# An encoder block on eight cores: straightened own segment with 256-column convolution taps, score tiles of 128 rows for the maxima, key copies on GpSimd

**Profile.** One profiled execution on the slowest core, in us unless ns is written; L12 is line 12 of the kernel. 1 busy time (PEld: TensorE's weight loads), 2 busy tenths in 40 slices (PEclk: granted clock), 3 DMA queues, 4 the chain that ended last, 5 costly groups with the idle time before them and its releaser, 6 DMA issues.

```text
span 731.5 us, 11090 instructions; the slowest of 8 cores (711.7 to 731.5 us)
## 1 busy us (share of the span) xinstructions
PE 610.2 (83%) x4194; PEld 558.3 (76%) x4194; DVE 518.4 (71%) x842; ACT 379.0 (52%) x776; POOL 197.5 (27%) x107
## 2 busy tenths in 40 slices
PE   0698197899589899976899998986988889999993
PEld 0498186869588676766799998976988889999992
DVE  1467646648965586599978888068899999985334
ACT  4752536534666344355598834454554554655420
POOL 0005600000022464489500033223444535110002
PEclk9999588989899699768699998987999999999997
DMA  8985940607214344354100034412665556545521
GB/s 252 297 270 149 310 172 1 230 0 234 113 59 146 142 174 173 126 167 119 50 2 2 2 115 131 159 57 77 211 189 177 185 174 199 173 145 172 174 87 58
DMA packets 28567, 103.71 MB, mean 142 GB/s; under 512 B 3937, under 2 KB 4706, under 8 KB 27106
## 3 DMA queue, kind: packets, MB, share of 16 engines
q1 hardware_dynamic: 28514, 103.00, 43.5%
HBM read 101.94 MB, written 1.05 MB: 141 GB/s over the span
## 4 chain that ended last, share of the span: by engine, by line
PE 44%; DVE 35%; issue 8%; ACT 7%; DMA 6%; SPq 1%; DVEq 0%; ACTq 0%
PE ps L94 11%; PE ps L95 9%; PE ps L96 9%; DVE w_lo L345 6%; DMA x_pair<-in_x_pairs 4%; DVE ff_lo L1141 4%; PE ps L1338 3%; DVE conv_b L1131 3%; ACT w_hi L342 2%; DVE p_lo L1040 2%; DVE conv_b L1137 2%; PE ps L1406 2%; DVE conv_a L1131 2%; PE ps L1408 2%; PE ps L1407 2%
## 5 line engine op out<-in xcount | busy, mean ns | idle before, releaser
L94 PE MATMUL ps<-h_hi,w_hi 128*128 128x260 f32 x480 | 148.0, 308 | 19.3 <-DVE w_lo L345 10.5
L345 POOL TENSOR_TENSOR w_lo<-w_st,w_hi 128x1024 fp32r<-128x1024 f32 x27 | 68.9, 2551 | 326.5 <-ACT w_hi L342 326.5
L345 DVE TENSOR_TENSOR w_lo<-w_st,w_hi 128x1024 fp32r<-128x1024 f32 x79 | 103.4, 1320 | 63.2 <-ACT w_hi L342 62.9
L95 PE MATMUL ps<-h_lo,w_hi 128*128 128x260 f32 x480 | 139.9, 291 | 0.0
L96 PE MATMUL ps<-h_hi,w_lo 128*128 128x260 f32 x480 | 139.4, 290 | 0.0
L94 PEld LDWEIGHTS ps<-h_hi,w_hi 128*128 128x128 f32 x480 | 94.2, 196 | 40.7 <-issue 23.9
L342 ACT ACTIVATE w_hi<-w_st 128x1024 fp32r<-128x1024 f32 x106 | 110.5, 1050 | 10.5 <-DMA w_st<-in_w_stream 10.4
L95 PEld LDWEIGHTS ps<-h_lo,w_hi 128*128 128x128 f32 x480 | 94.8, 198 | 0.0
L96 PEld LDWEIGHTS ps<-h_hi,w_lo 128*128 128x128 f32 x480 | 94.8, 198 | 0.0
L1040 DVE TENSOR_TENSOR p_lo<-p_f,p_hi 128x260 fp32r<-128x260 f32 x128 | 78.0, 633 | 8.7 <-ACT p_hi L696 7.9
L709 ACT ACTIVATE p_f<-ps 128x260 f32<-128x260 f32 x128 | 49.8, 393 | 25.7 <-PE ps L1391 22.1
(11 more groups left out here) (217 smaller groups left out, 1591.5 us busy)
## 6 DMA issues: line engine op xcount, KB each, us to landing
w_st<-in_w_stream SPq DMA_DIRECT2D x106, 512.0 KB, 3.6
ada_st<-in_w_ada SPq DMA_DIRECT2D x28, 512.0 KB, 4.4
x_pair<-in_x_pairs SPq DMA_DIRECT2D x8, 1024.0 KB, 12.0
xt_st<-in_x_t SPq DMA_DIRECT2D x16, 512.0 KB, 5.3
ada_early<-in_w_ada SPq DMA_DIRECT2D x12, 512.0 KB, 8.9
ada_late<-in_w_ada SPq DMA_DIRECT2D x8, 512.0 KB, 4.7
pos<-in_pos SPq DMA_DIRECT2D x1, 1056.0 KB
x_own<-in_x_own SPq DMA_DIRECT2D x1, 1040.0 KB, 14.6
```

The source lines that it names most:

```text
L94: pe.matmul(out, w_hi, x_hi, start=first, stop=False)
L95: pe.matmul(out, w_hi, x_lo, start=False, stop=False)
L345: self.engine.tensor_tensor(w_lo[u][:], w_st[u][:], w_hi[u][:], ALU.subtract)\
```

**Timings so far.**

| what | before |
|---|---|
| median of 3 runs | 732.38 us (729.56 to 739.18) |
| profiled execution | 733.31 us, span of its slowest core 731.5 us |
| spans of the cores | 711.7 to 731.5 us, granted clocks 0.904 to 0.931 |
| TensorE matmul busy | 610.2 us (83%) |
| VectorE busy | 518.4 us (71%) |
| ScalarE busy | 379.0 us (52%) |
| GpSimd busy | 197.5 us (27%) |
| chain that ended last, by engine | PE 44%, DVE 35%, issue 8%, ACT 7%, DMA 6% |

**Task.**

```python
mod = (silu(c) @ w_ada + b_ada)                    # six parts of 1024: "ada"
shift1, scale1, gate1, shift2, scale2, gate2 = split(mod, 6)
h = rms_norm(x, mix_pre_g) * (1 + scale1) + shift1
z = h @ w_in                                       # q, k, v, f, gates g_a and g_f
q, k = rope(rms_norm(q)), rope(rms_norm(k))        # 8 query heads, 2 key heads of 64
y_attn = softmax(q @ k.T / 8) @ v @ w_attn_branch
y_four = real(fft2(f)) @ w_fourier_branch
y = (g_a * y_attn + g_f * y_four) @ w_out
x = x + gate1 * rms_norm(y, mix_post_g)

h = rms_norm(x, ffn_pre_g) * (1 + scale2) + shift2
u = conv3(h @ w_up, conv_w) + conv_b               # 5632 channels; width 3 over positions
a, b = split(u, 2)
y = (gelu(a) * b) @ w_down
x = x + gate2 * rms_norm(y, ffn_post_g)
```

**Modification.** The second segment of a core's tokens is now in rising order, and the Fourier step that makes its columns reads its table backwards to match. Each outer tap is thus one VectorE instruction over both segments (256 columns), where it was two of 128. The up projection uses six PSUM banks instead of four, and its first four blocks are taken together: for each of the eight input chunks, TensorE does the three matmuls of all four blocks.

GpSimd gives up all its work from the second normalisation on (weight remainders, late modulation rows, a third of the normalised channels, a third of the output); VectorE takes it over, the modulation rows with one instruction each where GpSimd used two, and the normalisations in passes over two or four channel chunks. The lower half of the keys is copied (`k2`) by GpSimd in four pieces over four gate blocks, where VectorE did it in eight pieces in one. The units contract over all 128 rows of `q1` (the rounded query twice) and `k1` (rounded key and its remainder), where they took the first 64.

```diff
+U_BANKS, U_FIRST = 6, 4
...
 def lo_on_pool(n):
 
-    return (W_G <= n < W_UP and n % 2 == 1) or (W_UP <= n < W_DN and n % 4 == 3)
+    return W_G <= n < W_UP and n % 2 == 1
...
+        elif n >= N_LATE:
+            engine.wait_ge(s_adv, KD + n - N_LATE + 1)
...
+            if j == UNITS_FROM:
+                pool.wait_ge(s_qT, 4 * len(QT))
+                pool.wait_ge(s_k1, NPAIR)
+            if 0 <= j - UNITS_FROM < NPAIR // 2:
+                cols = slice(4 * P * (j - UNITS_FROM), 4 * P * (j - UNITS_FROM + 1))
+                pool.tensor_copy(k2[0:HD, :, cols], k1[0:HD, :, cols]).then_inc(s_k2, 1)
...
         low.upto(W_UP + 1)
-        for k in range(KD):
-            if on_pool(k):
-                post1(pool, k, s_x1p)
-        pool.wait_ge(s_rs3, 2)
-        for k in range(KD):
-            if on_pool(k):
-                normed(pool, k, s_hnp)
-        for i in range(2 * NP):
-            low.upto(W_UP + i + AHEAD)
-            if i % 4 == 3 and i // 4 < KD:
-                ada(N_LATE + i // 4)
-        low.upto(NW)
-        for k in range(KD):
-            if on_pool(k):
-                post2(pool, k, s_op)
...
-            act.wait_ge(s_x1p if on_pool(k) else s_x1, 2 * pool_before(k, on_pool(k)) + 2)
-            act.activation(y2_sq[:, k, :], x1[:, k, :], ACT.Square).then_inc(s_x1q, 1)
+        for k in range(0, KD, 2):
+            act.wait_ge(s_x1, 2 + k // 2 + 1)
+            act.activation(y2_sq[:, k:k + 2, :], x1[:, k:k + 2, :], ACT.Square).then_inc(s_x1q, 1)
...
+        def ada_late_part(n):
+            k, (u, filled) = n % KD, ada_slot(n)
+            acc, c = ada_acc(PARTS - 1), c_act[:, k:k + 1]
+            dve.wait_ge(s_ast[u], 16 * filled)
+            if k == 0:
+                dve.tensor_scalar(acc[:], ada_st(n)[:], c, None, ALU.mult).then_inc(s_adv, 1)
+            else:
+                dve.wait_ge(s_adv, KD + k)
+                dve.scalar_tensor_tensor(acc[:], ada_st(n)[:], c, acc[:], ALU.mult, ALU.add).then_inc(s_adv, 1)
...
-            if j == UNITS_FROM:
-                dve.wait_ge(s_qT, 4 * len(QT))
-                for b in range(NPAIR):
-                    k2_copy(dve, b)
...
+        dve.wait_ge(s_y2q, KD)
+        for k in (0, 4):
+            dve.tensor_tensor(y2[:, k:k + 4, :], y2[:, k:k + 4, :], t_rstd[:].unsqueeze(1).broadcast_to([P, 4, T]), ALU.mult).then_inc(s_x1, 1)
+        for k in range(0, KD, 2):
+            dve.wait_ge(s_x1, k // 4 + 1)
+            dve.tensor_tensor(x1[:, k:k + 2, :], y2[:, k:k + 2, :], xo[:, k:k + 2, :], ALU.add).then_inc(s_x1, 1)
...
-        low.upto(W_UP + 2)
+        low.upto(W_UP + AHEAD)
...
+            dve.wait_ge(s_x1g, k + 2)
+            dve.tensor_tensor(h_f[:, k:k + 2, :], h_f[:, k:k + 2, :], t_rstd[:].unsqueeze(1).broadcast_to([P, 2, T]), ALU.mult).then_inc(s_hn, 1)
+            dve.wait_ge(s_hn, k + 1)
+            rim = h_f[:, k:k + 2, 0::T - 1]
+            dve.tensor_tensor(rim, rim, edge[:, k:k + 2, :], ALU.add).then_inc(s_hn, 1)
+            if k:
                 h_low(k - 2)
+                h_low(k - 1)
...
-                    dve.wait_ge(s_cv, 4 * i + 2)
-                for a in range(2):
-                    tap = 2 * (side ^ a)
-                    dve.scalar_tensor_tensor(cv[c % 2][q][:, a, :], u[:, a, 2 * side:2 * side + P], conv[:, ch, tap:tap + 1],
-                                             cv[c % 2][q][:, a, :], ALU.mult, ALU.add).then_inc(s_cv, 1)
+                    dve.wait_ge(s_cv, 2 * i + 1)
+                tap = 2 * side
+                dve.scalar_tensor_tensor(cv[c % 2][q][:], u[:, :, tap:tap + P], conv[:, ch, tap:tap + 1], cv[c % 2][q][:], ALU.mult, ALU.add)\
+                    .then_inc(s_cv, 1)
...
+            if i % 4 == 3 and i // 4 < KD:
+                ada_late_part(N_LATE + i // 4)
...
+        for half in (0, 4):
+            dve.wait_ge(s_y3q, KD)
+            dve.tensor_tensor(y3[:, half:half + 4, :], y3[:, half:half + 4, :], t_rstd[:, 0:OWN].unsqueeze(1).broadcast_to([P, 4, OWN]), ALU.mult)\
+                .then_inc(s_o, 1)
+            dve.wait_ge(s_o, half // 4 * 3 + 1)
+            for k in range(half, half + 4):
+                m = dve.tensor_tensor(two(o_st[:, k, :]), two(y3[:, k, :]), two(x1[:, k, :])[:, :, 1:P + 1], ALU.add)
+                if k % 2:
+                    m.then_inc(s_o, 1)
...
-            rows = q1[0:HD, NH // NKV * g:NH // NKV * (g + 1), :].rearrange("p h q -> p (h q)")[:, row_of(i):row_of(i) + ROWS]
+            rows = q1[:, NH // NKV * g:NH // NKV * (g + 1), :].rearrange("p h q -> p (h q)")[:, row_of(i):row_of(i) + ROWS]
...
-                m = pe.matmul(ps[0:ROWS, b + j, :], rows, k1[0:HD, g, keys], start=True, stop=True)
+                m = pe.matmul(ps[0:ROWS, b + j, :], rows, k1[:, g, keys], start=True, stop=True)
...
+        lo_done(pe, W_UP + U_FIRST - 1)
+        for k in range(KD):
+            pe.wait_ge(s_hlo, 1 + k + 1)
+            for i in range(U_FIRST):
+                m = product3(pe, ps[:, i, 0:T], block(w_hi, W_UP + i, k), block(w_lo, W_UP + i, k), h_hi[:, k, :], h_lo[:, k, :],
+                             k == 0, k == KD - 1)
+                if k == KD - 1:
+                    m.then_inc(s_wuse, 1)
+        for i in range(U_FIRST, 2 * NP):
             lo_done(pe, W_UP + i)
-            if i >= 4:
-                pe.wait_ge(s_cv, 4 * (i - 3))
+            if i >= U_BANKS:
+                pe.wait_ge(s_cv, 2 * (i - U_BANKS + 1))
...
-                    spots = slice(part * KP + a, part * KP + a + SEG)
+                    spots = slice(part * KP + SEG, part * KP, -1) if a else slice(part * KP, part * KP + SEG)
...
-    return np.concatenate([P * core - 1 + i, S - P * core - i])
+    return np.concatenate([P * core - 1 + i, S - P * core - P - 1 + i])
```

More of the change, by code:

```diff
@@ L425, in sync @@
         for k in range(0, KD, 2):
-            for engine_done, of_pool in ((s_o, False), (s_op, True)):
-                sp.wait_ge(engine_done, 2 * pool_before(k + 2, of_pool))
+            sp.wait_ge(s_o, k // 4 + k // 2 + 2)
             sp.dma_start(out[:, k:k + 2], o_st[:, k:k + 2]).then_inc(s_out, 16)
@@ L740, in scalar @@
         for k in range(KD):
-            act.wait_ge(s_hnp if on_pool(k) else s_hn, 2 * pool_before(k, on_pool(k)) + 2)
+            act.wait_ge(s_hn, 2 * (k // 2) + 2)
             act.activation(h_hi[:, k, :], h_f[:, k, :], ACT.Identity, bias=mod[:, SHIFT2, k:k + 1]).then_inc(s_hhi, 1)
@@ L751, in scalar @@
             ch = q * NP + c
-            u = ps[:, i % 4, 0:T].rearrange("p (a t) -> p a t", a=2)
+            u = ps[:, i % U_BANKS, 0:T].rearrange("p (a t) -> p a t", a=2)
             act.activation(cv[c % 2][q][:], u[:, :, 1:P + 1], ACT.Identity, scale=conv[:, ch, 1:2], bias=conv[:, ch, 3:4])\
@@ L768, in gelu @@
     def gelu(act, c):
-        act.wait_ge(s_cv, 2 * (2 * c + 1) * 2)
+        act.wait_ge(s_cv, 2 * (2 * c + 1))
         if c >= 2:
@@ L1087, in vector @@
         dve.wait_ge(s_rs2, 1)
-        for k in range(KD):
-            if not on_pool(k):
-                post1(dve, k, s_x1)
+        dve.wait_ge(s_y2q, KD)
[4 more added lines that the diff above has]
+            dve.tensor_tensor(x1[:, k:k + 2, :], y2[:, k:k + 2, :], xo[:, k:k + 2, :], ALU.add).then_inc(s_x1, 1)
         for i in (3, 4):
@@ L1101, in vector @@
         dve.wait_ge(s_edge, 2)
-        rim = t_rstd[:].rearrange("p (a t) -> p a t", a=2)[:, :, 0]
+        rim = t_rstd[:, 0::T - 1]
         dve.tensor_tensor(rim, rim, mask[:], ALU.mult).then_inc(s_rs3, 1)
@@ L1124, in outer_taps @@
             dve.wait_ge(s_cc, i + 1)
-            u = ps[:, i % 4, 0:T].rearrange("p (a t) -> p a t", a=2)
+            u = ps[:, i % U_BANKS, 0:T].rearrange("p (a t) -> p a t", a=2)
             for side in range(2):
                 if side:
-                    dve.wait_ge(s_cv, 4 * i + 2)
-                for a in range(2):
-                    tap = 2 * (side ^ a)
-                    dve.scalar_tensor_tensor(cv[c % 2][q][:, a, :], u[:, a, 2 * side:2 * side + P], conv[:, ch, tap:tap + 1],
-                                             cv[c % 2][q][:, a, :], ALU.mult, ALU.add).then_inc(s_cv, 1)
+                    dve.wait_ge(s_cv, 2 * i + 1)
+                tap = 2 * side
+                dve.scalar_tensor_tensor(cv[c % 2][q][:], u[:, :, tap:tap + P], conv[:, ch, tap:tap + 1], cv[c % 2][q][:], ALU.mult, ALU.add)\
+                    .then_inc(s_cv, 1)
         def gated(c):
             dve.wait_ge(s_ge, c + 1)
-            dve.wait_ge(s_cv, 8 * (c + 1))
+            dve.wait_ge(s_cv, 4 * (c + 1))
             dve.tensor_tensor(cv[c % 2][1][:], cv[c % 2][1][:], ge[c % 2][:], ALU.mult).then_inc(s_ff, 1)
@@ L1157, in vector @@
         dve.wait_ge(s_rs4, 1)
[L1158 to L1189, removed]
-        two = lambda a: a.rearrange("p (a t) -> p a t", a=2)
-        engine.tensor_tensor(two(o_st[:, k, :]), two(y3[:, k, :]), two(x1[:, k, :])[:, :, 1:P + 1], ALU.add).then_inc(done, 1)
+        two = lambda a: a.rearrange("p (a t) -> p a t", a=2)
```

(21 more changed lines are left out.)

**After the run.** Run time went down by 4.9%.

The kernel before took 735.78 us in the median of four runs (729.56 to 739.71), the changed one 699.75 us (698.33 to 727.50); the ratio is 0.951 (95% interval 0.943 to 0.959), so about 5% faster.

A forecast was written before the change was run, and what follows sets the result against it. The prediction took TensorE, stalled by key copies, to pace the maxima stage and VectorE the up projection. From 732 us it took 8 (maxima), 14 (up projection), 4 (normalisation) and 1.5 (tail): about 704 us, range 687 to 720.

The forecast's parts named there:

- the mechanism: Up projection: VectorE is the limit, stretched by a working GpSimd; without it VectorE and TensorE run nearly level, about 14 us less.
- the gating: Up projection: the change takes some 6 us of gating work away from VectorE.
- the taps: Up projection: 176 taps of 345 ns become 88 of about 460 ns, some 20 us less for VectorE.
- the work taken over: Up projection: VectorE gains 11 weight remainders and 8 modulation steps of about 1.2 us, 23 us.
- First four blocks together: Start of the up projection: the first four channels, taken together, need about 15 us.
- the stall behind them: Up projection, after the first four channels: about 3 us, as their successors' weights are not split yet.
- this step: Maxima stage: moving the key copies to GpSimd saves about 8 us; 128 rows instead of 64 leave the score tiles' time unchanged.
- the clock: Maxima stage: a low granted clock, 0.56 in one slice, follows the key copies' stall and goes when they move to GpSimd.
- The stall: Maxima stage: VectorE's key copies hold up reading the maxima; some 48 TensorE matmuls missing in two slices, about 8 us with the clock.
- the term that was put at nothing: Maxima stage: score tiles taking 128 rows instead of 64 should leave their time as it is.
- Normalisation and tail: Normalisation ahead of the up projection, in fewer and undisturbed instructions, gives about 4 us; the tail gives 1.5 us.
- The feared outcome: Up projection: VectorE paces each channel at 3.7 us, clock falling, kernel 728 us; a result within 2% had chance 0.09.

**Why the prediction was right in its sum and wrong in one step.**

**Main cause.** The kernel went from 735.78 to 699.75 us (ratio 0.951, interval 0.943 to 0.959). The larger part came from the up projection, where the stretch from the first `h_lo` to the down projection fell from 152.8 to 134.7 us, mainly because GpSimd stopped working beside VectorE. With GpSimd's remainders and modulation rows alone put back, the stretch took 146.7 us, 12 of the 18.1 us. The second part came from the maxima stage, 77.1 to 64.9 us, mainly because the score tiles use 128 rows, so that TensorE no longer changes shape between 64-row and 128-row matmuls. With 64 rows alone put back, the stage took 73.1 us.

**Up projection: the mechanism was right.** The prediction said that VectorE was the limit, that a busy GpSimd stretched its instructions, and that without it VectorE (2.9 us a block) and TensorE (3.0 us) would run level at 3.1 us, for 14 us less. It came out at 3.01 us a block (from 498.4 to 618.9 us for 40 blocks on core 4), with 2.9 us of waits behind the first four blocks in it, and with TensorE busy throughout from 520 us on. One sum doesn't close: 15 us for the first four blocks, 3 us of stall and 40 x 3.1 us make 142 us, which is 11 us under the 152.8 us of the kernel before and not 14. Measured were 134.7 us. The single sizes: `ff_lo` 1519 to 420 ns, 22 x 1.10 = 24 us, as forecast; the gating 738 to 426 ns, 7 us for 6; the taps 176 x 345 ns to 88 x 481 ns, 18.4 us for 20; the work taken over 11 x 1.22 + 9.7 = 23.1 us for 23. The "stretching" is a wait: a VectorE subtraction with two operands in SBUF that met a GpSimd instruction ended only after it, `ff_lo` at up to 2,625 ns where 420 ns is its undisturbed time. Of the 18.1 us that the stretch gave, the wider taps alone were worth 4.6 us (with 128-column taps put back, 139.3 us). Put back one at a time, GpSimd's work (12.0 us), the taps (4.6 us) and the order of the first blocks (-1.7 us), with 2.6 us from the normalisation below, make 17.5 of the 18.1 us. The six PSUM banks were not taken back alone, and GpSimd's remainders and modulation rows were put back only together.

**First four blocks together.** The 15 us for them were 13.3, and the stall behind them (forecast as 3 us) was 2.9 us of waits for `w_lo`. What the prediction didn't ask is whether the order paid. With the blocks taken one by one the stretch took 133.0 us instead of 134.7: the order cost 1.7 us, since no weight slot comes free while four blocks share TensorE (nothing was loaded from 490 to 495 us).

**Maxima stage: this step failed.** The prediction put 8 us on the key copies (a stall of TensorE and the half clock behind it) and said that 128 rows instead of 64 should leave the tiles' time as it is. The stage gave 12.2 us, and the runs showed the opposite order. With the copies alone back on VectorE the stage took 66.1 us, 1.2 more than the changed kernel's 64.9; beside 64-row tiles they were worth 4.0 us. The rows were worth 8.2 us, or 11.0 beside the old copies; on cores whose granted clock was 1.00 throughout the stage, 7.0 us (63.5 against 70.5). The cause is not the matmul, whose shortest time is 383 ns with 64 rows and 387 with 128, but the change of shape: each visit of TensorE to 64-row tiles among 128-row matmuls added 0.39 us. With 64-row tiles two at a time, half the visits, the stage took 63.9 us. The missed sign was in the profile before: 58 matmuls in 10 us in which TensorE counted as busy throughout, while single 260-column matmuls started every 0.12 us.

Of the copies, the clock was rightly seen: on six of eight cores of the kernel before, the granted clock averaged 0.87 to 0.91 in the stage and the stage took 77.0 to 80.1 us, on the two at 0.98 it took 73.0 and 73.1. The stall was not what the change removed. TensorE waited 3.1 us for maxima before (core 7) and 7.1 us after (core 4), because the quicker units now come as fast as VectorE can read them, one reading taking 1.22 us. That 8 us was forecast where 12.2 us came is therefore luck to a good part: the term that was put at nothing carried most of it.

**Normalisation and tail.** Forecast 4 and 1.5 us; measured 0.7 us up to the first `h_lo`, another 2.6 us between the first and the last one (7.0 to 4.4 us, counted in the 18.1), and 1.6 us in the tail. The forecast of 14 us for the up projection and 4 us for the normalisation thus meets 18.8 us for both. The down projection, not forecast, gave 1.6 us; in the kernel before its first matmuls waited 1.3 us for a late `w_lo`, after the change not at all.

**The other side.** The feared outcome, VectorE pacing each block at 3.7 us with a falling clock, didn't come near: on core 4 the granted clock was 1.00 in every window of 10 us from 500 to 620 us, and from 520 us on VectorE was busy for 9.79 us at most while TensorE had no gap.

**What to carry to other kernels.**

An engine that takes work off VectorE can still slow the stage: here GpSimd's 11 remainders and eight modulation rows took about 23 us off VectorE and cost 12 us of time, because VectorE's subtractions with two SBUF operands waited for GpSimd's instructions to end (3.6 times as long for `ff_lo` in the mean). Before giving a helper work, count what it does to its neighbour's instructions, form by form, and look at the longest of each form and not only at the mean.

When small products stand between full ones, look at the start-to-start times across the border, not at the durations; filling the contraction to 128 rows and putting the small products together both brought the stage from 73 to 64 or 65 us. Compare stages at like granted clock before splitting a gain. And before joining blocks to start sooner, check which buffers the joint group holds until its end.

**What the runs showed of the hardware that was not expected.**

- A visit to 64-row matmuls among 128-row ones cost 0.39 us at full clock, the same for two matmuls as for four in one visit. The attention's matmuls with 65 rows show no such gap: in the changed kernel, core 4, one starts at 341.70 us between 128-row ones at 341.57 and 341.82 us, 0.12 to 0.13 us apart like all the others.
- A GpSimd instruction of 2.4 to 2.6 us held VectorE's subtractions with two SBUF operands until its end. It left VectorE's taps (one operand in PSUM) untouched, 345 ns either way at 128 columns and 481 at 256, while `ff_lo` of the same width went from 420 to 1517 ns in the mean.
- Full busy time of TensorE hid the cost of the borders: the maxima stage before had slices of 10.00 busy us with 58 matmuls, after the change up to 70 in 9.71 us.
